# Forgetting attention: the exponentials that finish the softmax reciprocals are issued behind the next weights

## The edit

`sums` keeps the two logarithms. Their exponentials move into a function `shares`. In a window ScalarE now issues them behind the weights of unit 1 (step 2, for the second half of the pair before) and behind those of unit 5 (step 10, for the first half of this pair). Behind the last pair both are issued as before. VectorE's and TensorE's programs are the same.

```diff
--- before.py
+++ after.py
@@ -1689,12 +1689,16 @@
                 act.wait_ge(S("f_exp"), 24 * p + 2 * i + hh + 1)
                 A(pth[x][:, 0:n], pr[x][:, 0:n], ACT.Copy).then_inc(S("f_ph"), 1)
 
+
         def sums(p, par, c):
 
             act.wait_ge(S("f_pv"), NU * p + (NU if c else 4))
             for hh in range(2):
                 r, o = slice(64 * hh, 64 * hh + 64), slice(64 - 64 * hh, 128 - 64 * hh)
                 A(share_of(p, par, c)[r, :], bank(4 + hh)[o, :], ACT.Ln).then_inc(S("f_ln"), 1)
+
+        def shares(p, par, c):
+
             for hh in range(2):
                 r = slice(64 * hh, 64 * hh + 64)
                 act.wait_ge(S("f_ln"), 4 * p + 2 * c + hh + 1)
@@ -1711,6 +1715,10 @@
                         gate(p)
                     if h % 2 == 0:
                         weigh(p, par, h // 2, like)
+                    if h == 2 and carry:
+                        shares(p - 1, 1 - par, 1)
+                    if h == 10:
+                        shares(p, par, 0)
                     if h == 0:
                         values_high(p, like)
                     if h == 1 and carry:
@@ -1733,6 +1741,7 @@
             window(2 * i + 2, 0, 2)
         window(7, 1, 7, project_more=False)
         sums(7, 1, 1)
+        shares(7, 1, 1)
         act.wait_ge(S("f_inv"), 32)
         end(act)
```

## The program it belongs to

```python
def fox_attention(q, k, v, log_f):
    c = jnp.cumsum(log_f, axis=-1)
    def block(args):
        logits = (jnp.einsum('bhqd,bhkd->bhqk', qb, k).astype(jnp.float32) * scale
                  + cb[..., :, None] - c[..., None, :])
        mask = key_pos[None, :] <= q_pos[:, None]
        probs = jax.nn.softmax(jnp.where(mask, logits, -jnp.inf), axis=-1)
        return jnp.einsum('bhqk,bhkd->bhqd', probs.astype(v.dtype), v)
...
def fox_mixer(h, w_in, b_f, q_gain, k_gain, w_out):
    q, k, v, g, f_logit = jnp.split(h @ w_in, ...)
    log_f = jax.nn.log_sigmoid(f_logit.astype(jnp.float32) + b_f.astype(jnp.float32))
    qh = rms_norm(to_heads(q, FOX_HEADS), q_gain)
    kh = rms_norm(to_heads(k, FOX_HEADS), k_gain)
    o = fox_attention(qh, kh, vh, log_f.transpose(0, 2, 1))
    return (o * jax.nn.silu(g)) @ w_out
```

## Where the time went without the edit

| what | value |
|---|---|
| median of three runs | 3256.74 us (3254.31 to 3262.19) |
| the profiled execution | 3259.94 us, span 3258.0 us |
| TensorE busy (PE) | 2992.2 us, 92% |
| VectorE busy (DVE) | 1779.4 us, 55% |
| ScalarE busy (ACT) | 1088.9 us, 33% |
| GpSimd busy (POOL) | 1276.4 us, 39% |
| PE in the chain that ended last | 62% |
| attention, first seven windows | from about 2350 to 2948 us of the span |
| attention, last window | from about 2948 to 3022 us |

### Profiler output for the unedited kernel

How to read it: one execution, slowest core, us unless ns; L and a number is a source line. 1 busy time by engine, 2 the same in 40 slices (tenths; PEclk the granted TensorE clock), 3 DMA queues, 4 the chain that set the end, 5 groups by cost and what they waited for, 6 DMA issues and landing times.

```text
span 3258.0 us, 40033 instructions
## 1 busy us (share of the span) xinstructions
PE 2992.2 (92%) x13898; PEld 2302.8 (71%) x13898; DVE 1779.4 (55%) x2308; ACT 1088.9 (33%) x1414; POOL 1276.4 (39%) x1546
## 2 busy tenths in 40 slices
PE   5999999978999998989799999998999999998997
PEld 2788777756778786867688887776676666665775
DVE  4599999974354316353723322435456555556353
ACT  4343354423120000001332222223455556665332
POOL 0344444446735433436423323775212112111575
PEclk7899999989999999999899999999999999998999
DMA  9111122254311231113311012233322112111323
GB/s 378 58 66 61 61 65 68 69 194 149 106 40 48 70 125 39 48 34 126 105 38 33 26 39 97 93 89 123 59 46 46 39 40 46 47 39 40 130 81 112
DMA packets 101656, 258.46 MB, mean 79 GB/s; under 512 B 24513, under 2 KB 25601, under 8 KB 99985
## 3 DMA queue, kind: packets, MB, share of 16 engines
q1 hardware_dynamic: 71824, 189.43, 19.6%
q10 hardware_dynamic: 29696, 67.21, 5.7%
HBM read 223.97 MB, written 32.64 MB: 79 GB/s over the span
## 4 chain that ended last, share of the span: by engine, by line
PE 62%; DVE 17%; issue 9%; ACT 6%; POOL 4%; DMA 1%; DVEq 1%; SPq 0%; POOLq 0%; ACTq 0%
PE ps L579 16%; PE ps L580 15%; PE ps L581 15%; DVE ps L1936 4%; POOL t_wl L537 3%; PE ps L1068 2%; DVE t_tt L1881 1%; PE ps L1085 1%; POOL t_wh L532 1%; PE ps L882 1%; PE ps L883 1%; PE ps L884 1%; DVE t_pr L2395 1%; DVE t_pb L2154 1%; PE ps L1105 1%
## 5 line engine op out<-in xcount | busy, mean ns | idle before, releaser
L579 PE MATMUL ps<-t_h_hi,t_wh 128*128 128x512 f32 x2464 | 1018.9, 414 | 76.8 <-POOLq L540 38.8
L532 POOL CAST t_wh<-t_wst 128x1024 fp32r<-128x1024 f32 (+2 forms) x306 | 333.1, 1089 | 1840.5 <-PE ps L581 1653.6
L580 PE MATMUL ps<-t_h_lo,t_wh 128*128 128x512 f32 x2464 | 984.4, 400 | 0.0
L581 PE MATMUL ps<-t_h_hi,t_wl 128*128 128x512 f32 x2464 | 983.5, 399 | 0.0
L537 POOL TENSOR_TENSOR t_wl<-t_wst,t_wh 128x256 fp32r<-128x256 f32 (+2 forms) x1224 | 937.0, 796 | 24.5
L579 PEld LDWEIGHTS ps<-t_h_hi,t_wh 128*128 128x128 f32 x2464 | 471.3, 191 | 226.5 <-issue 99.4
L581 PEld LDWEIGHTS ps<-t_h_hi,t_wl 128*128 128x128 f32 x2464 | 469.9, 191 | 115.8
L580 PEld LDWEIGHTS ps<-t_h_lo,t_wh 128*128 128x128 f32 x2464 | 471.2, 191 | 113.7 <-issue 9.7
L1936 DVE SCALAR_TENSOR_TENSOR ps<-t_upad,t_vec,ps 128x1024 f32<-128x1024 f32 x224 | 274.6, 1283 | 6.6 <-DVE ps L1930 0.8
L579 PE MATMUL ps<-t_y_hi,t_wh 128*128 128x512 f32 x512 | 208.7, 408 | 25.3 <-DVEq L264 14.6
L581 PE MATMUL ps<-t_y_hi,t_wl 128*128 128x512 f32 x512 | 205.1, 401 | 0.0
(11 more groups left out here) (342 smaller groups left out, 4255.9 us busy)
## 6 DMA issues: line engine op xcount, KB each, us to landing
t_modw<-w_mod SPq DMA_DIRECT2D x12, 2048.0 KB, 11.6
t_wst<-w_even_in SPq DMA_DIRECT2D x40, 512.0 KB, 3.5
t_wst<-w_ple SPq DMA_DIRECT2D x64, 320.0 KB, 2.8
t_wst<-w_even_out SPq DMA_DIRECT2D x32, 512.0 KB, 3.6
t_wst<-w_fox_in SPq DMA_DIRECT2D x32, 512.0 KB, 3.6
t_xr<-x_d ACTq DMA_DIRECT2D x6, 2048.0 KB, 12.0
t_wst<-w_gla_in SPq DMA_DIRECT2D x24, 512.0 KB, 3.8
t_wst<-w_odd_in_a SPq DMA_DIRECT2D x16, 512.0 KB, 3.6
```

Of the source, the lines that this page charges most:

```text
L532: pool.tensor_copy(wh[b][:, 0:w], wst[b][:, 0:w]).then_inc(S("w_high"), 1)
L579: pe.matmul(o, w1, x1, start=start and k == 0, stop=False)
L580: pe.matmul(o, w1, x2, start=False, stop=False)
L581: last = pe.matmul(o, w2, x1, start=False, stop=stop and k == kts - 1)
```

## Forecast, written ahead of the run

TensorE was taken to bound the attention, busy 560 of 598 us over its first seven windows. Savings of 17 + 4 + 2.5 less 7 given back made 16.5 us, so 3240 us, range 3226 to 3253.

## On the chip

New time over old: 0.9952, so close to no change.

The changed kernel takes 3242.82 us (median of 4 runs, 3239.73 to 3248.18), the kernel before beside it 3259.47 us (median of 4, 3254.31 to 3262.93). The ratio is 0.9952 with a 95% interval of 0.9930 to 0.9974, that is 16.6 us less, 8 to 23 us by the interval.

What follows compares the result with a forecast made beforehand.

Steps and rivals of the forecast that it cites:

- faster as the likeliest case: Whole kernel: faster by over 0.3% was given a chance of 0.79, within 0.3% 0.18, slower 0.03.
- The square comes 2.57 us earlier and covers the wait; 17 us.: Seven attention windows: ScalarE's square of the next keys moves ahead of load and exponentials, removing TensorE's 2.5 us waits; 17 us.
- About 1 us per window is given back, 7 us in all.: Next pair on ScalarE: keys' root ends as late as before, weights move at most 0.8 us; new TensorE waits, 7 us.
- The rival with 3259 us: Late root gives back all 2.5 us per window; VectorE's wait for later shares adds 0.5 us each; 3259 us.
- The granted clock returns when the gaps go; 4 us.: First seven windows, granted clock 0.99: without TensorE's gaps perhaps 4 of the 6 us lost to the clock return.
- The last window saves 1.3 us in each half; 2.5 us.: Last window: the exponentials leave the path once per query half, some 1.3 us each, 2.5 us together.

## Review

### Why the prediction was right, and which of its terms were not

The main cause: TensorE bounds the attention, and in each of seven windows it stood about 2.5 us waiting for the square of the next pair's keys, 17.3 us in all, because ScalarE first did the table load and the two exponentials of the first query half. Moving those behind the square took the waits away. With the change for the first half alone the kernel took 3242.99 us (3257.99 us before it, timed beside it), as much as with the whole change (3242.82 us, from 3259.47 us); with the second half alone it took 3254.55 us beside 3257.99 us, which is not clear of noise, and the waits were back at 17.7 us. With the first half's exponentials between the square and the weights it took 3241.52 us beside 3257.99 us: it is the square's place that counts, not that of the weights.

The forecast was 3240 us, 16.5 us less than the 3256.74 us then on record, with faster as the likeliest case; 3242.82 us were measured, 16.6 us less, with an interval of 8 to 23 us. That the two differences are the same is in part luck, since two of the four terms went otherwise than forecast and the interval is far wider than the match. The terms:

- **The square comes 2.57 us earlier and covers the wait; 17 us.** This step held. The wait vanished in all seven windows, and the copies and the square ran without a table load of their own. Their place is worth what was said of it: with both exponentials of the first half left out, so that nothing was put in front of later work, a window at full clock fell from 91.9 to 89.3 us, by 2.6 us.
- **About 1 us per window is given back, 7 us in all.** The size held, the place did not. At full clock a window fell by 1.55 us (91.91 to 90.36 us), 1.0 us less than the square's advance. The prediction looked for the loss at the weights behind the root of the keys; TensorE never waited for those there. It waited for the low parts of the next keys, 0.8 us in four windows. The exponentials now stand in front of the root, so that it ended only 0.5 us earlier against TensorE's first value product of the second query half (10.96 us behind it, before 11.45 us), and the normed keys and their low parts follow from it: VectorE waited 11.9 us in seven times for that root, before 0.6 us. Without those exponentials it ended 9.78 us behind it, and TensorE's waits were gone. The rival with 3259 us took the same late root and let it give back all 2.5 us; about 1.0 us was given back. It added a wait of VectorE for the later shares, and no such wait stands in the trace.
- **The granted clock returns when the gaps go; 4 us.** The size is near, the mechanism was wrong. The clock still dropped to about half for a few microseconds in three of the six windows compared, where it was four before. Nor does the number of drops follow the waits for the square: with the second half's change alone, and all the waits there, it was one; with the first half alone, and none of them, it was three. What changed is what a drop costs. It used to lengthen a window by about 1.6 us (93.5 against 91.9 us), and now lengthens it by 0.3 us (90.7 against 90.4 us). In a window with a drop TensorE is later at the maxima and finds the low parts of the keys ready, so the drop fills the time in which it would have waited. With the first half's exponentials left out, where this wait is gone, a drop cost 1.4 us again (90.7 against 89.3 us).
- **The last window saves 1.3 us in each half; 2.5 us.** Mis-sized: only one half saved anything. From TensorE's first value product of the last window to its first product of the output projection it was 50.6 us before and 50.8 us with the first half's exponentials moved alone; in the five traces in which those of the second half of the pair before were moved it was 48.8 to 49.2 us, wherever the first half's stood, 49.1 us of it with the change. The granted clock of this stretch, 0.70 before and 0.78 to 0.81 in those five, can have a part in it, but hardly the main one: at nearly the same clock it was 50.8 us with the first half's moved alone (0.77) and 49.2 us with the second half's alone (0.78). So the second half's brought about 1.5 us, and the first half's gave nothing there, although the weights behind them did come 1.3 us earlier.

In the profiled pair the attention, from the first value product of the second query half of the first pair to the output projection, is 18.9 us shorter. By the terms above, six windows at 1.55 us are 9.3 us, and the drops are 5.5 us (four at 1.6 us before, three at 0.3 us after). A last 0.9 us of these six windows is the one that took 92.78 us at full clock before. The seventh window, up to the first value product of the last one, gave 1.7 us, and what follows 1.5 us. The number of drops is scatter and differs from execution to execution: with the second half's change alone, and the same waits for the square as before, the six windows took 554.1 instead of 558.9 us. So up to 5 us of the 18.9 us can come from which two executions were profiled; the medians of the whole kernel are 16.6 us apart.

Where the first half's 1.3 us went is read from the last window. VectorE, ScalarE and GpSimd in the timeline before:

```profile
2990.90 1.21 ACT L1697 ACTIVATE t_abc<-ps 64x512 f32<-64x512 f32 x2
...
2994.03 2.79 POOL L537 TENSOR_TENSOR t_wl<-t_wst,t_wh 128x256 fp32r<-128x256 f32 x4
2994.72 1.15 ACT L1686 ACTIVATE t_pr<-t_pr 128x512 f32<-128x512 f32 x2
...
2996.43 1.54 DVE L2406 TENSOR_TENSOR t_ptl<-t_pr,t_pth 128x512 fp32r<-128x512 f32 x2 [3.69 <-ACT t_pth L1690]
2997.90 1.40 DVE L2426 TENSOR_TENSOR t_yf<-t_yf,t_abc 64x512 f32<-64x512 f32 x2
2999.32 1.41 DVE L2395 SCALAR_TENSOR_TENSOR t_pr<-ps,t_negct,t_abc 128x512 f32<-128x512 f32 x2
```

And with the change:

```profile
2978.75 1.21 ACT L1698 ACTIVATE t_abc<-ps 64x512 f32<-64x512 f32 x2
...
2981.27 1.15 ACT L1686 ACTIVATE t_pr<-t_pr 128x512 f32<-128x512 f32 x2
2982.32 4.22 POOL L537 TENSOR_TENSOR t_wl<-t_wst,t_wh 128x256 fp32r<-128x256 f32 x4
...
2982.97 1.83 DVE L2415 TENSOR_TENSOR t_ptl<-t_pr,t_pth 128x512 fp32r<-128x512 f32 x2 [2.63 <-ACT t_pth L1690]
...
2984.73 2.37 DVE L2435 TENSOR_TENSOR t_yf<-t_yf,t_abc 64x512 f32<-64x512 f32 x2
2987.13 1.41 DVE L2404 SCALAR_TENSOR_TENSOR t_pr<-ps,t_negct,t_abc 128x512 f32<-128x512 f32 x2
```

From the logarithms to the weights it was 3.82 us and is 2.52 us. But VectorE's low parts and its products with the shares took 1.54 + 1.40 us and take 1.83 + 2.37 us, and from the logarithms to the next scores it is 8.38 us instead of 8.42 us. VectorE now does both while GpSimd is subtracting for the next weight tiles; before, GpSimd was done at 2996.82 us, ahead of the products. With the second half's change alone, the first half's order is that of before and GpSimd worked there later, until 6.9 us behind the start of the logarithms; VectorE's low parts then took 1.90 us, and it was 8.77 us to the next scores. That fits. But no run took GpSimd's work away from there, so this cause is read from the traces and not shown by an experiment.

A table load was neither saved nor added: both kernels have 189 of them in the span. The Trainium skill's page "ScalarE: Activation LUTs", section "Table sets: the hidden batching unit", says that copies and other cheap functions are in every set; the trace agrees, as the copies behind the logarithms ran with no load. The same section lists a set that holds both the exponential and the logarithm, with one load for the two; in this kernel's trace each of the 16 pairs of reciprocals had one load of 1.28 us at its logarithms and another at its exponentials before the change, and the measurement decides.

### What to carry to other kernels

Where one engine runs in program order and another waits for one of its results, look at what stands between that result's inputs and itself, table loads included: here one load and two small exponentials in front of a square cost the bounding engine 2.5 us seven times. What is moved must land in front of something that has slack; it landed in front of the root of the keys, and 1 us of the 2.6 us per window came back there as a wait for another operand. Before such a gain is booked in full, look for the second operand of the same chain.

### What the runs showed of the hardware

VectorE and GpSimd slow each other down. A pair of VectorE's subtractions of 512 columns with both operands in SBUF takes 1.29 us; the 13 pairs that ran in the first seven windows while GpSimd was casting and subtracting took 2.13 us each, before the change and after it, and each of them overlaps GpSimd's work. GpSimd's cast, 1.04 us, took 1.17 to 1.55 us where it began behind such a pair, and kept its 1.04 us where it began first. VectorE's pair at 2630.35 us and GpSimd beside it, with the change:

```profile
2630.35 2.13 DVE L2415 TENSOR_TENSOR t_ptl<-t_pr,t_pth 128x512 fp32r<-128x512 f32 x2
```

```profile
2630.39 1.55 POOL L532 CAST t_wh<-t_wst 128x1024 fp32r<-128x1024 f32 x1 [13.93 <-PE ps L581]
2632.02 4.11 POOL L537 TENSOR_TENSOR t_wl<-t_wst,t_wh 128x256 fp32r<-128x256 f32 x4
```

TensorE waits 1.3 us for just this pair in the first window and 1.6 us in each of the six others. The Trainium skill's page "SBUF — State Buffer", section "SBUF: two separate sides", says that GpSimd and a VectorE operation with two SBUF inputs take turns at one shared pair of ports; these durations agree with it.

TensorE's granted clock differs between windows with the same work and nearly the same waits. In two stretches of 4 us with the change, 0.3 and 0.4 us after the same wait of 1.61 us and the same first product behind it, it was 0.57 in one, near the level of 1.2 GHz for most of it, and 1.00, that is 2.4 GHz, in the other:

```profile
2633.00:2637.00 4.00, 4.00 (x9) 2.49 (x8) 2.57 (x3) 3.94 (x6) 3.13 (x4) 0.57 0.00 0
2723.80:2727.80 4.00, 4.00 (x15) 2.36 (x14) 2.47 (x3) 3.94 (x6) 3.02 (x3) 1.00 0.01 4
```

So one profile of each kernel compares such stretches badly. Windows at full clock without a turn of the loop agree within 0.1 us: 91.85 to 91.91 us in four with the waits for the square, 90.35 to 90.37 us in three with the exponentials between the square and the weights, and 90.66 to 90.68 us in two with the load in front of the square. They show an effect of 0.3 us. The first window and those with a turn of the loop do not: at full clock the latter took 92.2 to 92.8 us with the waits for the square.
